# State-space stage of a hybrid decoder step: where the decode rows, the group's normalisation and the next group's last convolution stand in a group's tail

## The chip, the core and the metric

One core of a Trainium2 chip runs the whole kernel in one launch. The metric is the device time of that launch in microseconds (us); for profiles one execution is recorded with every instruction's start and length. Engines: PE (TensorE: matmuls and transposes), DVE (VectorE), ACT (ScalarE), POOL (GpSimd), SP (which only starts transfers).

## The reference, cut to what matters

The kernel computes one decoder layer for a prompt of 1024 tokens and eight single-token samples; together they are 1032 columns of every activation. The part that changes is the Mamba-2 mixer, 8 groups of 4 heads with one B and one C vector of 128 each:

```python
xbc, ssm_buf_new = causal_dwconv(xbc, ssm_buf, ssm_conv_w)      # 4 taps
xbc = jax.nn.silu(xbc + ssm_conv_b)
...
def step(S, inp):                                                # over chunks; here 8 of 128 tokens
    y_off = einsum('blgs,bgrps,bgrl->blgrp', Cc_i, S, din)
    S = S * dch + einsum('blgs,bgrl,blgrp->bgrps', Bc_i, dout, xdt_i)
y_b = (y + ssm_D * xs) * silu(z)
y_b = rmsnorm(y_b per group of 256 channels, ssm_norm_w)
```

The eight samples run the same recurrence for one token each, from a state of their own.

## The kernel before, in words

The state-space stage takes the eight groups g one after the other (`body(g, ...)` on each engine; the first and the last, on ACT the last two, are written out and the others are a hardware loop). While PE works on group g it also makes the projections of group g+1. This is the **fill**: `bcxz(g + 1, a, z)` issues k-steps a to z of 144, each of three 128x344 matmuls (L1034 to L1036: high part by high, low by high, high by low). Eight k-steps make a third of a 128x1032 tile in a bank of 0 to 2, which ACT copies out (`evac`, L1904 for the four tiles of B, x, x, C, L1907 for the two z tiles). The weights come from a slab: ACT rounds the high part (`high_weights`, L1641), POOL subtracts it (L3039), and PE waits for POOL before the first k-step of a tile. `SFILL` says how many k-steps follow each step of group g.

On group g PE runs in this order: the last input rows (`rw`, L1361), transposes of B (`tb`, L1366) and of x (`tx`, L1371), sample rows (`t8`, L1376) and products of C and B (`cb`, L1379), then the recurrence over 8 chunks (`scan0` to `scan7`), the final state (`fs`, L1409), the decode rows `bb0, bb1, cc0, cc1` (L1415: each spreads four of eight rows of B or C over 128 partitions, an operand with eight rows), the rest of the fill (16 k-steps, `norm`), the sum of squares of the decode outputs (`n8`, L1422) and the transposes of the outputs (`to0` to `to3`, L1429), which wait for ACT to have scaled them (`ys_ready`, L2052). Banks 3 to 7 are handed round in the order of a list (`snames`); `taken` waits until a bank's reader is done.

DVE does the recurrence's elementwise work, the decode products (L2712 to L2721), the decode outputs and their squares (L2723 to L2725), the reciprocal of the group's root mean square (`srn`, L2727), the decode norm (L2730, L2733) and empties the output transposes (L2738). Beside this it convolves group g+1: tile u in four steps (u, i), i = 0 at L2225 and the three others at L2229 and L2231, then ACT's tanh of tile u (`stanh`, L1915), then `mix` u (L2567, tanh plus one times the tile), which PE's transposes of group g+1 wait for (`sx_ready`: mix0 for tb, mix1 and mix2 for tx, mix3 for t8 and cb). A table says after which step each piece stands:

```python
"scan6": [(2, 3)], "scan7": [(3, 0), (3, 1), (3, 2), (3, 3), "mix2"], "end": ["mix3"]}
```

A new body starts on DVE with a copy of the group's decay rows (`shs`, L2601), which ACT's first `decays` (L1939 eight times, then L1943) waits for; after it come `conv_columns` (L2554 to L2556), the scaled inputs out of the tx banks (L2618), the sample inputs, the two mixes of z (L2573), the skip terms, which are the last readers of the tx banks (L2640), and the masking of cb.

Of the kernel before, what the change touches and what calls it, by code (L numbers as in the profile page):

```python
# [11 lines left out]
P = 128  # L12
# [71 lines left out]
def hybrid_step(nc, io):  # L84
# [40 lines left out]
    with ExitStack() as ctx:  # L125
# [401 lines left out]
        snames = ["rw"] + ["tb0", "tb1", "tx0", "tx1", "tx2", "tx3", "t8", "cb0", "cb1"]  # L527
        for c in range(NC):
            snames += [(f"su{c}", 5 + c % 2), (f"y{c}", 3 + c % 2)] + ([(f"tz{c // 2}", 7)] if c % 2 else [])
        snames += [("fs", 7), "bb0", "bb1", "cc0", "cc1", "n8", "to0", "to1", "to2", "to3"]  # L530
# [442 lines left out]
        def _(pe):  # L973
# [376 lines left out]
            def body(g, more):  # L1350
# [33 lines left out]
                for c in range(NC):  # L1384
# [21 lines left out]
                    fill(f"scan{c}")  # L1406
                taken(G, "su7", g)
                hand(G, "fs", g, lambda bk: (
                    pe.transpose(bk[:, i * P:(i + 1) * P], cols(SST[0], i), ident[:, :]) for i in range(2)))  # L1409
                fill("fs")  # L1410
                pe.wait_ge(bc8_ready, g + 1)
                for part_, name in enumerate(("bb", "cc")):
                    for j in range(2):
                        hand(G, f"{name}{j}", g, lambda bk, j=j, part_=part_: (
                            pe.matmul(cols(bk, i), ident[0:NB, 4 * j + i:4 * j + i + 1].broadcast_to([NB, P]),  # L1415
                                      bc8[:, part_ * P:(part_ + 1) * P], start=True, stop=True) for i in range(4)))
                fill("decode")
                if more:
                    fill("norm")
                pe.wait_ge(y8sq_ready, g + 1)  # L1420
# [178 lines left out]
        def _(act):  # L1599
# [392 lines left out]
            def body(g, first, more, then):  # L1992
# [14 lines left out]
                if not more:  # L2007
                    memory_squares()
                    memory_rows()
                act.wait_ge(shs_ready, g + 1)  # L2010
                decays(g, 0)
                evac("tb")
# [9 lines left out]
                for c in range(NC):  # L2022
                    evac(f"scan{c}")
# [8 lines left out]
                for c in range(NC - 2, NC):  # L2032
                    squares(g, c)
                act.wait_ge(srw_stored, 96 * g + 96)
# [5 lines left out]
                evac("fs")  # L2040
                if then:
                    high_weights((6 * g, W_SSM + 12))
                if more:
                    stanh(g + 1, 3)
                act.wait_ge(ysq_ready, NC * g + NC)
                act.activation(ssq, ssq, ACT.Sqrt, scale=1.0 / (2 * P), bias=eps[:, :]).then_inc(yroot_ready, 1)
                evac("decode")
                move(G, "n8", g, r8[:, 0:NB], lambda bk: bk[:, 0:NB], ACT.Sqrt, scale=1.0 / (2 * P), bias=eps[:, :])
                act.wait_ge(yrn_ready, g + 1)
                for c in range(NC):  # L2050
                    part_ = yt[:, 2 * P * c:2 * P * (c + 1)]
                    act.activation(part_, part_, ACT.Copy, scale=srn[:, c:c + 1]).then_inc(ys_ready, 1)  # L2052
# [1170 lines left out]
```

## Time and profile before

| | |
|---|---|
| median of three runs | 3505.74 us (3505.01 to 3505.9) |
| the profiled execution's own time | 3503.55 us |
| its span in the trace | 3501.8 us |
| PE busy | 3342.1 us, 95% of the span |
| DVE, ACT, POOL busy | 1696.7, 1024.4, 967.9 us |
| mean granted PE clock | 0.968 of full speed |

The state-space groups stand at about 1263 to 2090 us of the span; a steady group takes 105.6 us, from one group's first cb matmul to the next one's. Groups 1 to 6 are the loop's. All times below are taken from the group whose tail begins at 1634 us, and from the head of the next group up to its cb matmuls at 1683.63 us. The time over 3342.1 us is the time in which no matmul ran, and a busy PE can still be one at half clock.

### The profile page before, as it was taken

Reading aid. Unit: us, or ns where it says so; the run is one execution under the profiler, and the core shown is the slowest. Engines: PE = TensorE matmul, PEld = TensorE weight load, DVE = VectorE, ACT = ScalarE, POOL = GpSimd, SP = SyncE. Lnnn points to the kernel's source line nnn. Section 1 sums busy time; section 2 is a strip of 40 time slices with the busy share of each in tenths; the row PEclk is TensorE's granted clock in tenths of the full one; section 3 lists DMA queues with packets and bytes.
Section 4 is the critical chain, followed back from the end, with each engine's and each line's share of the span. In section 5 each row is a group of like instructions: output and inputs, shape, how many; then the busy total and the mean of one; then the engine's idle time right before and its main releaser. Section 6 shows DMA issues by size and latency. Waiting matters only on the chain.

```text
span 3501.8 us, 55140 instructions
## 1 busy us (share of the span) xinstructions
PE 3342.1 (95%) x21375; PEld 3191.1 (91%) x21375; DVE 1696.7 (48%) x2656; ACT 1024.4 (29%) x2240; POOL 967.9 (28%) x438
## 2 busy tenths in 40 slices
PE   8899999999999999999999899999899999999998
PEld 7899999998899999899999778999658999999998
DVE  5766566666300367878777833141342242323133
ACT  5344334344311244443444522031231110101010
POOL 3221122222121221111111102224324444444452
PEclk9999999999999999999999999999889999999999
DMA  4111101111222223322322354223121111111111
GB/s 134 50 45 44 43 24 49 43 49 38 94 83 78 85 67 81 86 75 73 92 84 80 96 191 165 64 97 102 60 103 42 49 42 48 42 48 48 47 43 67
DMA packets 339221, 249.59 MB, mean 71 GB/s; under 512 B 13652, under 2 KB 320413, under 8 KB 339029
## 3 DMA queue, kind: packets, MB, share of 16 engines
q1 hardware_dynamic: 323310, 228.32, 21.7%
q10 hardware_dynamic: 15792, 19.60, 1.6%
q8 instruction: 84, 1.38, 0.2%
q14 instruction: 35, 0.29, 0.0%
HBM read 201.57 MB, written 46.78 MB: 71 GB/s over the span
## 4 chain that ended last, share of the span: by engine, by line
PE 75%; DVE 14%; issue 4%; ACT 4%; DMA 1%; POOL 1%; DVEq 0%; ACTq 0%; SPq 0%; POOLq 0%
PE psum L1490 9%; PE psum L1492 9%; PE psum L1491 9%; PE psum L1034 8%; PE psum L1036 8%; PE psum L1035 8%; PE psum L1168 4%; PE psum L1344 2%; PE psum L1346 2%; PE psum L1345 2%; DVE arena L2229 2%; PE psum L1159 1%; PE psum L1552 1%; PE psum L1304 1%; PE psum L1526 1%
## 5 line engine op out<-in xcount | busy, mean ns | idle before, releaser
L1034 PE MATMUL psum<-xh,whe 128*128 128x344 f32 x2304 | 776.9, 337 | 0.5 <-issue 0.5
L1035 PE MATMUL psum<-xl,whe 128*128 128x344 f32 x2304 | 743.3, 323 | 0.0
L1036 PE MATMUL psum<-xh,wle 128*128 128x344 f32 x2304 | 743.2, 323 | 0.0
L3039 POOL TENSOR_TENSOR wle<-slab,whe 128x1024 fp32r<-128x1024 f32 x104 | 256.8, 2470 | 1449.7 <-ACT whe L1641 1449.7
L1034 PEld LDWEIGHTS psum<-xh,whe 128*128 128x128 f32 x2304 | 441.3, 192 | 4.6 <-issue 2.5
L1035 PEld LDWEIGHTS psum<-xl,whe 128*128 128x128 f32 x2304 | 441.6, 192 | 0.6
L1036 PEld LDWEIGHTS psum<-xh,wle 128*128 128x128 f32 x2304 | 439.2, 191 | 0.0
L3131 POOL TENSOR_SCALAR wparts<-slab 128x1024 fp32r<-128x1024 f32 x80 | 221.9, 2774 | 500.0 <-POOLq L68 500.0
L1490 PE MATMUL psum<-at,wparts 128*128 128x344 f32 x960 | 309.7, 323 | 4.0 <-DVE r L2948 4.0
L1492 PE MATMUL psum<-at,wparts 128*128 128x344 f32 x960 | 308.2, 321 | 0.0
L1491 PE MATMUL psum<-xlow,wparts 128*128 128x344 f32 x960 | 306.2, 319 | 0.0
L1491 PE MATMUL psum<-r,wparts 128*128 128x344 f32 x768 | 247.0, 322 | 0.0
L1490 PE MATMUL psum<-hB,wparts 128*128 128x344 f32 x768 | 245.6, 320 | 0.0
L1492 PE MATMUL psum<-hB,wparts 128*128 128x344 f32 x768 | 244.9, 319 | 0.0
L3132 POOL TENSOR_TENSOR wparts<-slab,wparts 128x1024 fp32r<-128x1024 f32 x80 | 207.7, 2596 | 6.7
L1607 ACT ACTIVATE arena<-psum 128x512 f32<-128x512 f32 (+6 forms) x240 | 111.0, 485 | 332.1 <-PE psum L1175 173.9
L1490 PEld LDWEIGHTS psum<-at,wparts 128*128 128x128 f32 x960 | 182.1, 190 | 5.4 <-DVE r L2948 5.1
L2172 ACT ACTIVATE arena<-psum 128x344 f32 (+1 forms) x96 | 43.6, 454 | 484.1 <-PE psum L1492 484.1
L1492 PEld LDWEIGHTS psum<-at,wparts 128*128 128x128 f32 x960 | 182.2, 190 | 0.0
L1491 PEld LDWEIGHTS psum<-xlow,wparts 128*128 128x128 f32 x960 | 180.0, 188 | 0.0
L2461 DVE TENSOR_TENSOR arena<-arena,psum 128x512 f32<-128x512 f32 x144 | 99.1, 688 | 121.0 <-PE psum L1168 119.8
L2229 DVE SCALAR_TENSOR_TENSOR arena<-arena,tables 128x1024 f32<-128x1024 f32 x96 | 148.1, 1542 | 4.3 <-DVE arena L2692 1.5
(420 smaller groups left out, 6579.9 us busy)
## 6 DMA issues: line engine op xcount, KB each, us to landing
slab<-in_w_in_dram SPq DMA_DIRECT2D x96, 512.0 KB, 3.9
arena<-d_rows SPq DMA_DIRECT2D x40, 512.0 KB, 5.6
slab<-in_w_ff_up_dram SPq DMA_DIRECT2D x32, 512.0 KB, 3.9
slab<-in_w_ff_down_dram SPq DMA_DIRECT2D x32, 512.0 KB, 3.7
out_dram<-arena SPq DMA_DIRECT2D x24, 512.0 KB, 4.5
arena<-in_state_ssm_dram SPq DMA_DIRECT2D x16, 512.0 KB, 6.2
d_yb<-arena SPq DMA_DIRECT2D x16, 512.0 KB, 4.5
slab<-in_w_ssm_up_dram SPq DMA_DIRECT2D x16, 512.0 KB, 3.7
```

The costliest lines, as they stand in the source:

```text
L1034: pe.matmul(out, w_hi, a_hi, start=(k == 0), stop=False)
L1035: pe.matmul(out, w_hi, a_lo, start=False, stop=False)
L1036: mm = pe.matmul(out, w_lo, a_hi, start=False, stop=(k == KT - 1))
L1168: pe.matmul(cols(bk, i), cols(Pp, 4 * j + i), cols(src, 4 * j + i), start=True, stop=True) for i in range(4)))
L1490: pe.matmul(out, w_hi, x_hi, start=(k == 0), stop=False)
L1491: pe.matmul(out, w_hi, x_lo, start=False, stop=False)
L1492: mm = pe.matmul(out, w_lo, x_hi, start=False, stop=(k == KT - 1))
L1607: act.activation(dst, src(got(plan, name, it)), func, **kw).then_inc(bank_taken[plan.bank(name)], 1)
L2229: dve.scalar_tensor_tensor(out=y[:, 0:T], in0=x[:, i:i + T], scalar=col[:, 24 + i:25 + i], in1=y[:, 0:T], op0=ALU.mult, op1=ALU.add)
L3039: pool.tensor_tensor(rounded(wle[slot]), slab[slot][:, :], whe[slot], ALU.subtract).then_inc(wlo_ready, 1)
L3131: do(pool.tensor_scalar(rounded(wh[slot]), slab[slot][:, :], 1.0, None, ALU.mult))
L3132: pool.tensor_tensor(rounded(wl[slot]), slab[slot][:, :], wh[slot], ALU.subtract).then_inc(w_split, 1)
```

## The change

It moves work among a group's last steps and into the next group's first. **PE**, in all groups but the last: the 16 k-steps that followed scan7 and fs are cut into four runs of four, each behind one of bb0, bb1, cc0, cc1; fs comes after them. Banks are handed round anew (rw in bank 7, the transposes after it in other banks). **DVE**: scan7 has no pieces beside it any more, so the decode products follow the recurrence at once; the reciprocal for the group's norm stands between the bb and the cc products; mix2 and (3, 0) stand after the decode outputs; the output banks are emptied right after that; the decode norm and then the three taps (3, 1) to (3, 3) come behind; mix3 of the next group is done in the next body, behind the copies. **ACT**: the root for the norm stands before scan7's copy, the outputs are scaled before n8's root, and tanh 3 of the next group is done in the next body, behind its first decays (in the last body before the memory rows).

```diff
-        snames = ["rw"] + ["tb0", "tb1", "tx0", "tx1", "tx2", "tx3", "t8", "cb0", "cb1"]
+        snames = [("rw", 7)] + ["tb0", "tb1", "tx0", "tx1", "tx2", "tx3", "t8", "cb0", "cb1"]
         for c in range(NC):
             snames += [(f"su{c}", 5 + c % 2), (f"y{c}", 3 + c % 2)] + ([(f"tz{c // 2}", 7)] if c % 2 else [])
-        snames += [("fs", 7), "bb0", "bb1", "cc0", "cc1", "n8", "to0", "to1", "to2", "to3"]
+        snames += [("fs", 7)] + [(f"{n}{j}", 3 + 2 * i + j) for i, n in enumerate(("bb", "cc")) for j in range(2)] \
+            + [("n8", 7)] + [(f"to{p}", 3 + p) for p in range(4)]
         ssm_plan = Banks(gdn_plan.next_base(GH_N), snames)
...
                             pe.transpose(cols(bk, i), cols(zs[i % 2], c - 1 + i // 2), ident[:, :]) for i in range(4)))
-                    fill(f"scan{c}")
-                taken(G, "su7", g)
-                hand(G, "fs", g, lambda bk: (
-                    pe.transpose(bk[:, i * P:(i + 1) * P], cols(SST[0], i), ident[:, :]) for i in range(2)))
-                fill("fs")
+                    if c < NC - 1:
+                        fill(f"scan{c}")
+
+                def spread_rows(part_, j):
+                    hand(G, f"{('bb', 'cc')[part_]}{j}", g, lambda bk: (
+                        pe.matmul(cols(bk, i), ident[0:NB, 4 * j + i:4 * j + i + 1].broadcast_to([NB, P]),
+                                  bc8[:, part_ * P:(part_ + 1) * P], start=True, stop=True) for i in range(4)))
+
+                def final_state():
+                    taken(G, "su7", g)
+                    hand(G, "fs", g, lambda bk: (
+                        pe.transpose(bk[:, i * P:(i + 1) * P], cols(SST[0], i), ident[:, :]) for i in range(2)))
+
                 pe.wait_ge(bc8_ready, g + 1)
-                for part_, name in enumerate(("bb", "cc")):
-                    for j in range(2):
-                        hand(G, f"{name}{j}", g, lambda bk, j=j, part_=part_: (
-                            pe.matmul(cols(bk, i), ident[0:NB, 4 * j + i:4 * j + i + 1].broadcast_to([NB, P]),
-                                      bc8[:, part_ * P:(part_ + 1) * P], start=True, stop=True) for i in range(4)))
-                fill("decode")
                 if more:
+                    first = sfills(f"scan{NC - 1}")[0]
+                    for i in range(4):
+                        spread_rows(i // 2, i % 2)
+                        bcxz(g + 1, first + 4 * i, first + 4 * i + 4)
+                    final_state()
                     fill("norm")
+                else:
+                    fill(f"scan{NC - 1}")
+                    final_state()
+                    fill("fs")
+                    for i in range(4):
+                        spread_rows(i // 2, i % 2)
+                    fill("decode")
                 pe.wait_ge(y8sq_ready, g + 1)
...
                 if not more:
+                    stanh(g, 3)
                     memory_squares()
...
                 decays(g, 0)
+                if more and not first:
+                    stanh(g, 3)
                 evac("tb")
...
                 for c in range(NC):
-                    evac(f"scan{c}")
+                    if c < NC - 1:
+                        evac(f"scan{c}")
                     if more and c in (0, 2, 5):
...
                     squares(g, c)
+                act.wait_ge(ysq_ready, NC * g + NC)
+                act.activation(ssq, ssq, ACT.Sqrt, scale=1.0 / (2 * P), bias=eps[:, :]).then_inc(yroot_ready, 1)
+                evac(f"scan{NC - 1}")
+                if more:
+                    evac("fs")
                 act.wait_ge(srw_stored, 96 * g + 96)
...
                                   ).then_inc(stf_stored, 16)
-                evac("fs")
+                if not more:
+                    evac("fs")
                 if then:
                     high_weights((6 * g, W_SSM + 12))
-                if more:
-                    stanh(g + 1, 3)
-                act.wait_ge(ysq_ready, NC * g + NC)
-                act.activation(ssq, ssq, ACT.Sqrt, scale=1.0 / (2 * P), bias=eps[:, :]).then_inc(yroot_ready, 1)
-                evac("decode")
-                move(G, "n8", g, r8[:, 0:NB], lambda bk: bk[:, 0:NB], ACT.Sqrt, scale=1.0 / (2 * P), bias=eps[:, :])
                 act.wait_ge(yrn_ready, g + 1)
...
                     act.activation(part_, part_, ACT.Copy, scale=srn[:, c:c + 1]).then_inc(ys_ready, 1)
+                evac("decode")
+                move(G, "n8", g, r8[:, 0:NB], lambda bk: bk[:, 0:NB], ACT.Sqrt, scale=1.0 / (2 * P), bias=eps[:, :])
                 evac("norm")
                 if more:
-                    stanh(g + 1, 4)
-                    stanh(g + 1, 5)
+                    for u in range(4, 6):
+                        stanh(g + 1, u)
                 else:
...
                         "scan3": [(1, 3), "mix0"], "scan4": [(2, 0)], "scan5": [(2, 1), (2, 2), "mix1"],
-                        "scan6": [(2, 3)], "scan7": [(3, 0), (3, 1), (3, 2), (3, 3), "mix2"], "end": ["mix3"]}
-
-            def body(g, more):
+                        "scan6": [(2, 3)], "norm": ["mix2", (3, 0)], "end": [(3, 1), (3, 2), (3, 3)]}
+
+            def body(g, first, more):
                 def beside(step):
...
                 dve.tensor_copy(shx, dtx[:, bass.ds(g * 34, 34)]).then_inc(shx_ready, 1)
+                if not first:
+                    mix(g, 3)
                 if more:
...
                         do(dve.tensor_tensor(part, part, stmp, ALU.add))
+                dve.wait_ge(yroot_ready, g + 1)
+                dve.reciprocal(srn, ssq).then_inc(yrn_ready, 1)
                 for j in range(2):
...
                 dve.tensor_tensor(sq8, y8, y8, ALU.mult).then_inc(y8sq_ready, 1)
-                dve.wait_ge(yroot_ready, g + 1)
-                dve.reciprocal(srn, ssq).then_inc(yrn_ready, 1)
-                beside("end")
-                taken(G, "n8", g)
-                do(dve.reciprocal(r8[:, NB:2 * NB], r8[:, 0:NB]))
-                dve.wait_ge(ysq_ready, NC * g + NC)
-                for q in range(2):
-                    dve.scalar_tensor_tensor(out=yo8[q], in0=y8[:, q * NB:(q + 1) * NB], scalar=snw[:, q:q + 1],
-                                             in1=r8[:, NB:2 * NB], op0=ALU.mult, op1=ALU.mult)
+                beside("norm")
                 for p in range(4):
...
                     give(G, f"to{p}", ins)
+                taken(G, "n8", g)
+                do(dve.reciprocal(r8[:, NB:2 * NB], r8[:, 0:NB]))
+                dve.wait_ge(ysq_ready, NC * g + NC)
+                for q in range(2):
+                    ins = dve.scalar_tensor_tensor(out=yo8[q], in0=y8[:, q * NB:(q + 1) * NB], scalar=snw[:, q:q + 1],
+                                                   in1=r8[:, NB:2 * NB], op0=ALU.mult, op1=ALU.mult)
+                do(ins)
                 for p in range(4):
...
                 dve.sem_inc(yb_ready, 1)
-
-            body(0, True)
+                beside("end")
+
+            body(0, True, True)
             with dve.Fori(1, SG_N - 1) as g:
-                body(g, True)
-            body(SG_N - 1, False)
+                body(g, False, True)
+            body(SG_N - 1, False, False)
             dve.drain().then_inc(phase_done, 1)
```

On DVE, the end of the first group, from the last products of the decode outputs on: before, mix 3 (L2567) and the decode norm stand ahead of the eight output evictions (L2738).

```order
L2724 TENSOR_TENSOR tables<-tables 128x16
L2725 TENSOR_TENSOR tables<-tables 128x16
L2727 RECIPROCAL tables<-tables 128x8
L2567 SCALAR_TENSOR_TENSOR arena<-arena 128x1032
L2730 RECIPROCAL tables<-tables 128x8
L2733 SCALAR_TENSOR_TENSOR arena<-tables 128x8 x2
L2738 TENSOR_SCALAR arena<-psum,tables 128x256 x8
```

The same place of the changed kernel, whose line numbers have moved: L2750 is the square of the decode outputs, L2588 a mix, L2246 step 0 of a convolution, L2755 the evictions, L2759 and L2762 the decode norm, L2250 and L2252 a tap.

```order
L2750 TENSOR_TENSOR tables<-tables 128x16
L2588 SCALAR_TENSOR_TENSOR arena<-arena 128x1032
L2246 TENSOR_SCALAR arena<-arena,tables 128x1032
L2755 TENSOR_SCALAR arena<-psum,tables 128x256 x8
L2759 RECIPROCAL tables<-tables 128x8
L2762 SCALAR_TENSOR_TENSOR arena<-tables 128x8 x2
L2250 SCALAR_TENSOR_TENSOR arena<-arena,tables 128x1024
L2252 SCALAR_TENSOR_TENSOR arena<-tables,arena 128x8
```

The mix ahead of the evictions is now mix2, with the next tile's step 0 behind it; the taps that follow (three pairs, one is shown) are the last thing in the body. On DVE the start of a loop body, before: the copies of decay rows, norm weights and sample rows, then the convolution's columns.

```order
L2601 COPY shs<-tables 128x128
L2602 REGISTER_ALU
L2603 ISA
L2603 COPY tables<-vt 128x2
L2604 ISA
L2604 COPY tables<-dtx 128x34
L19 REGISTER_ALU
L2554 ISA
L2554 COPY tables<-tables 128x29
```

And of the changed kernel, where L2622 is the copy of the decay rows and L2575 the first of the columns:

```order
L2622 COPY shs<-tables 128x128
L2623 REGISTER_ALU
L2624 ISA
L2624 COPY tables<-vt 128x2
L2625 ISA
L2625 COPY tables<-dtx 128x34
L2587 REGISTER_ALU
L2588 SCALAR_TENSOR_TENSOR arena<-arena 128x1032
L19 REGISTER_ALU
L2575 ISA
L2575 COPY tables<-tables 128x29
```

Mix3 stands between the last copy and the columns, with a wait (L2587) for ACT's tanh. On ACT, the same body: the copies of tb (L1607), the first decays, a third of a tile and the next high weights, before:

```order
L1607 ACTIVATE arena<-psum 128x512
L1935 REGISTER_ALU
L1939 ACTIVATE arena<-arena,shs 128x128 x8
L1943 ACTIVATE arena<-arena 128x1024
L1898 REGISTER_ALU
L1904 ACTIVATE arena<-psum 128x344
L1640 ISA
L1641 ACTIVATE whe_52<-slab 128x1024
```

And of the changed kernel, with the decays at L1954 and L1958, the tanh at L1930 and the high weights at L1656:

```order
L1622 ACTIVATE arena<-psum 128x512
L1950 REGISTER_ALU
L1954 ACTIVATE arena<-arena,shs 128x128 x8
L1958 ACTIVATE arena<-arena 128x1024
L1928 REGISTER_ALU
L19 REGISTER_ALU
L1930 ACTIVATE arena<-arena 128x1032
L1913 REGISTER_ALU
L1919 ACTIVATE arena<-psum 128x344
L1655 ISA
L1656 ACTIVATE whe_52<-slab 128x1024
```

The tanh that mix3 waits for stands behind the decays, and ahead of the high weights that PE's next tile needs.

## Rows read from the trace of the kernel before

**Rows 1.** Page, part 1: busy time, share of the span, instructions of each engine.
```profile
PE 3342.1 (95%) x21375; PEld 3191.1 (91%) x21375; DVE 1696.7 (48%) x2656; ACT 1024.4 (29%) x2240; POOL 967.9 (28%) x438
```
**Rows 2.** PE timeline of a tail: start, us, engine, line, operation, tile, [idle before <-releaser].
```profile
1634.41 0.32 PE L1035 MATMUL psum<-xl,whe 128*128 128x344 f32 x1
...
1637.86 0.31 PE L1036 MATMUL psum<-xh,wle 128*128 128x344 f32 x1
...
1642.79 4.86 PE L1415 MATMUL psum<-tables,ident 8*128 8x128 f32 x32
...
1658.97 0.61 PE L1422 MATMUL psum<-tables,ones 128*128 128x8 f32 x4 [1.48 <-DVE tables L2725]
```
**Rows 3.** DVE timeline of the same tail, 1636 to 1661 us.
```profile
1636.83 0.41 DVE L2682 TENSOR_TENSOR arena<-arena,psum 128x256 f32<-128x256 f32 x1
...
1638.82 0.82 DVE L2225 TENSOR_SCALAR arena<-arena,tables 128x1032 f32<-128x1032 f32 x1 [0.24 <-ACT arena L1907]
...
1643.92 1.23 DVE L2567 SCALAR_TENSOR_TENSOR arena<-arena 128x1032 f32<-128x1032 f32 x1
1645.39 0.69 DVE L2712 TENSOR_TENSOR arena<-psum,tables 128x512 f32<-128x512 f32 x1 [0.24 <-DVE arena L2567]
1646.12 1.79 DVE L2715 TENSOR_TENSOR arena<-arena 128x512 f32<-128x512 f32 x1
...
1658.66 0.17 DVE L2725 TENSOR_TENSOR tables<-tables 128x16 f32<-128x16 f32 x1
...
1660.28 0.20 DVE L2730 RECIPROCAL tables<-tables 128x8 f32<-128x8 f32 x1 [0.22 <-DVE arena L2567]
```
**Rows 4.** DVE timeline from the output evictions into the next group's head.
```profile
1663.54 1.73 DVE L2738 TENSOR_SCALAR arena<-psum,tables 128x256 f32<-128x256 f32 x4 [0.37 <-PE psum L1429]
1666.32 0.23 DVE L2601 COPY shs<-tables 128x128 f32 x1 [1.06 <-remote]
...
1674.50 4.87 DVE L2618 TENSOR_TENSOR arena<-psum,shs 128x512 f32<-128x512 f32 x8 [6.71 <-PE psum L1371]
...
1679.92 2.38 DVE L2573 SCALAR_TENSOR_TENSOR arena<-arena 128x1032 f32<-128x1032 f32 x2
...
1682.88 2.48 DVE L2640 TENSOR_TENSOR arena<-psum,dcol 128x512 f32<-128x512 f32 x4 [0.30 <-DVE tables L2635]
```
**Rows 5.** PE timeline, the head's cb products.
```profile
1683.63 2.05 PE L1379 MATMUL psum<-arena 128*128 128x128 f32 x16
```
**Rows 6.** ACT timeline: a tanh of the convolution, and the head's first decays.
```profile
1612.86 1.05 ACT L1915 ACTIVATE arena<-arena 128x1032 f32<-128x1032 f32 x1
...
1670.80 2.45 ACT L1939 ACTIVATE arena<-arena,shs 128x128 f32<-128x128 f32 x8
1673.28 1.06 ACT L1943 ACTIVATE arena<-arena 128x1024 f32<-128x1024 f32 x1
```
**Rows 7.** POOL timeline: low weights in the tail and in the next head.
```profile
1644.45 2.91 POOL L3039 TENSOR_TENSOR wle<-slab,whe 128x1024 fp32r<-128x1024 f32 x1 [15.01 <-ACT whe L1641]
1675.72 2.40 POOL L3039 TENSOR_TENSOR wle<-slab,whe 128x1024 fp32r<-128x1024 f32 x1 [28.36 <-ACT whe L1641]
```
**Rows 8.** Windows: length, busy (count) PE PEld DVE ACT POOL, granted clock, DMA.
```profile
1647.70:1652.10 4.40, 4.40 (x16) 4.40 (x17) 4.11 (x7) 0.28 (x1) 0.00 (x0) 0.50 0.00 0
...
1661.00:1665.80 4.80, 4.44 (x23) 3.67 (x22) 3.48 (x8) 4.77 (x10) 0.00 (x0) 0.65 0.00 1
```
**Rows 9.** Last group's decode rows: PE, then DVE, by timeline.
```profile
2059.65 3.83 PE L1415 MATMUL psum<-tables,ident 8*128 8x128 f32 x32
...
2060.91 0.69 DVE L2712 TENSOR_TENSOR arena<-psum,tables 128x512 f32<-128x512 f32 x1 [7.14 <-PE psum L1415]
...
2072.91 0.17 DVE L2725 TENSOR_TENSOR tables<-tables 128x16 f32<-128x16 f32 x1
```
**Rows 10.** DVE timeline, tail of group 6 into the head of group 7.
```profile
1974.58 0.17 DVE L2725 TENSOR_TENSOR tables<-tables 128x16 f32<-128x16 f32 x1
...
1988.14 0.17 DVE L2629 RECIPROCAL mrn<-mstat 128x2 f32<-128x2 f32 x1 [0.50 <-ACT mstat L1958]
```

## The prediction

> **What bounds the kernel now.** The page's busy shares come first: PE computes for 3342.1 of 3501.8 us [rows 1], so an edit on another engine pays only where PE stands still or runs slow. The tail of a state-space group is such a place. In PE's timeline [rows 2] the dense matmuls end 1.48 us before the sum of squares of the decode outputs (L1422) starts, and DVE released it. DVE's timeline [rows 3] shows why: from 1638.82 us DVE works without a gap through the last convolution and mix2 (to 1645.39), the decode products and the squares (1658.66 + 0.17 = 1658.83). After that mix3 and the decode norm stand ahead of the evictions. The windows show a second cost: behind the decode rows PE runs 16 matmuls in 4.40 us at a granted clock of 0.50, and in the output transposes it stands at 0.65 [rows 8]; a clock of 0.50 is the lower of the two levels, 1.2 GHz. This costs PE time that it had to spare there, since DVE was later still. In the next head the roles change: DVE waits 6.71 us for PE's x transposes at 1674.50 [rows 4], and 9.13 us later PE starts the cb products at 1683.63 [rows 5]. So a gain in the tail must pass PE's fill, the new tanh-mix chain and DVE's x work before it counts. I therefore follow one boundary up to cb, whose position repeats from group to group.
>
> **The tail, PE.** A matmul at full clock starts every (1637.86 - 1634.41)/22 = 0.157 us [rows 2], a k-step of three costs 0.472. From about 1634.3 the new order has 32 k-steps (15.1 us), the 32 decode-row matmuls, fs and a short wait. The decode rows cost 4.86 us in this tail [rows 2] and 3.83 in the last group [rows 9]; I take 3.83, because dense work is now between them, and keep the other for the rivals. bb1 goes into y7's bank, which DVE leaves at 1637.24 [rows 3], 0.2 after PE wants it. With 0.3 for fs PE is done at 1634.3 + 15.1 + 3.8 + 0.3 + 0.2 = 1653.7. The sum of squares and the first transposes need about 1.0 more (0.61 for the one [rows 2], an estimate of 0.4 for the other): outputs from 1654.6 on.
>
> **The tail, DVE.** 1638.82 to 1645.39 leaves: 6.57 us. From bb to the squares the last group, with nothing beside it, takes 2073.08 - 2060.91 = 12.17 us [rows 9]; here it took 13.44, mostly one L2715 with 1.79 instead of 0.69, beside POOL's low weights from 1644.45 to 1647.36 [rows 3, 7]. The Trainium skill, "SBUF — State Buffer", section "SBUF: two separate sides", says that a DVE operation with two SBUF inputs and a GpSimd one reading SBUF hold an exclusive lock, whoever starts first, for its whole instruction. This trace agrees (1.79 against 0.69 us); by that rule the sum only changes if a low-weights operation lands on a critical two-input operation, which is rival B.
>
> With the small reciprocal added the squares end at 1638.8 + 12.2 + 0.1 = 1651.1, or 7.7 earlier. mix2 with its settling (1645.39 - 1643.92 = 1.47) and (3, 0) (0.82) [rows 3] come next, so DVE reaches the evictions at 1653.4 and waits 1.2 for PE. The tail becomes PE's. ACT's scaling is ahead of it: its reciprocal now comes before the cc products, so about 1652. Two halves of evictions at 1.73 [rows 4]: 1658.1. Decode norm, one reciprocal of 0.20, two like it and 0.22 to settle [rows 3]: 1658.9. Three taps, 1643.92 less the end of (3, 0) at 1638.82 + 0.82, 4.28 [rows 3]: 1663.2. The loop's turn, 1.06 [rows 4]: 1664.2.
>
> **The head.** shs is copied by 1664.5, 2.05 earlier than 1666.55 [rows 4]. Then a chain stands that had been spread out: ACT's decays, 1673.28 + 1.06 - 1670.80 = 3.54 us [rows 6], tanh 1.05 [rows 6], mix3 1.47 with its settling, and three column copies of about 0.17 each (like L2725 [rows 3]), 0.5: 1664.5 + 3.5 + 1.05 + 1.45 + 0.5 = 1671.0. There DVE can begin the x work, 3.5 before 1674.50. PE's x transposes are ready near 1670 by its own work (some 4.4 us earlier than in 1674.50's row, since the tail's outputs start that much earlier), so they no longer hold DVE; what is late next is mix3. Nothing in the 9.13 us that follow has changed, so cb starts at 1680.1: **-3.5 us**.
>
> **What is lost on the way.** PE gets ahead of DVE by this and stands still in the head. High weights 7 are now behind decays, tanh and a copy on ACT, hence POOL's low weights (2.40 [rows 7]) end near 1673.0 and PE, ready at about 1670.5, waits some 2.4 us; ahead of cb it waits some 3.3. Does the granted clock fall after such a wait? In rows 8 it is low around the waits of the old tail. The nearest price is the 0.50 stretch: 16 matmuls in 4.40 us where 16 × 0.157 = 2.5 would do, a loss of 1.9. The bounds are 0 and 1.9; since part of it would fall into the wait for cb, I take the middle, 0.95. That leaves **-2.6** per head.
>
> **The sum.** Six heads are in the loop (groups 1 to 6): -15.6. In the head of group 7 tanh comes before the memory rows: taps end 1663.2, tanh 1664.3, mix3 behind the copies 1666.2, the x work and its small operations 1679.92 - 1674.50 = 5.4 [rows 4]: 1671.6 for the memory rows' reciprocal (L2629), which stood 1988.14 - 1974.75 = 13.4 us behind the squares before [rows 10], that is at 1658.83 + 13.4 = 1672.2: half a microsecond, which I count as nothing. Group 7's own tail keeps its PE order: nothing. Costed at nothing are also ACT's reordered copies and the state's transfer (ACT stands idle for most of a tail, and if its scaling were 1.7 later it would only meet PE at 1653.7), the changed banks, and tanh 3 going behind an Exp rather than ahead of a root. 3503.55 - 15.6 = 3488 in terms of the profiled execution, which lies 2.2 below the median shown, so 3505.74 - 15.6 = **3490**.
>
> **The rivals.**
> A, the sum above: 3490, its own range 3479 (no clock loss, a shorter wait for tanh) to 3500. Chance 0.52.
>
> B, the same time: the delayed high weights 7 push the next low weights, and those of 8, against DVE. If one blocks the second z mix (L2573, two SBUF inputs, 1.19 us of the 2.38; new place 1671.0 + 5.4 + 1.2 = 1677.6 [rows 4]) it costs up to 2.4 [rows 7]. Low weights 8 I expect at about 1678: the 16 k-steps behind the x transposes, 16 × 0.472 = 7.6 us, end near 1676.7, and ACT's copy and rounding follow. With it goes nearly the full clock loss: -3.5 + 2.4 + 1.7 = +0.6 in each of six heads, 3509. For it: DVE's 1.79 in rows 3. Against: the order of the two requests would have to turn. Chance 0.20.
>
> C, slower: the decode rows pull PE down to 0.50 although k-steps stand between them. One low stretch cost (4.86 - 3.83) + 1.9 = 2.9 us [rows 2, 8, 9]; it was free, as DVE was late. Now PE sets the tail, and each microsecond delays the outputs. Two such stretches, 5.8, turn -2.6 into +3.2: 6 × 3.2 = +19, and up to +3 in the last head: 3528. It decides from 2.6 us lost in a tail. For it: the 0.50 window stands right behind these rows [rows 8]. Against: the last group ran the same 32 in 3.83 us [rows 9]. Chance 0.10.
>
> D, a larger gain: tanh and mix3 are hidden, for instance because decays on ACT start earlier than I think, and DVE starts x work when PE has it, near 1666.5; cb at 1675.6, -8.0 per head: 3458. Against: decays need shs, and tanh stands behind them. Chance 0.08.
>
> E, it does little: the chain of decays, tanh and mix3 takes some 3 us more than I add up (a copy on ACT ahead of it, settling, the lock of rows 3 and 7 on mix3, whose inputs are both in SBUF), so that DVE starts the x work near 1674 as before: 3500 to 3507. Chance 0.10.
>
> **How the numbers follow.** The likeliest is A, 3490. D (0.08) and C (0.10) may stay outside; the range takes in A, B and E with the bounds of the clock: 3472 to 3512; A alone 3479 to 3500. A measurement of this kernel can tell about 0.2%, 7 us, from no change: faster is below 3499, slower above 3513. Faster: nearly all of A, D, a little of E, 0.60. Same: most of B and E, a rest of A, 0.28. Slower: C and an edge of B, 0.12.
>
> **What the changed profile would show.** Right: the decode rows in four runs of eight with dense matmuls between at a clock near 1.0; the squares about 7.7 us earlier; DVE waiting for PE about 1 us ahead of the evictions; DVE idle for some 4 us in the head with ACT's tanh as the releaser of mix3; cb 2 to 4 us earlier from group to group in groups 2 to 6, 102 to 103 us each. Wrong: a clock near 0.5 in the interleaved stretch (C); L2573's second mix at 2.4 us or more beside low weights (B); no idle time ahead of mix3 (D); a PE wait for low weights 7 of far more than 2.4 us, which would also push tb's and tx's transposes behind it and with them everything up to cb.

## The result, and the profile after

The changed kernel takes 3532.23 us (median of four, 3527.84 to 3537.65) against 3505.82 for the kernel before: a ratio of 1.0074, 95% interval 1.0057 to 1.0092. It is 26 us slower; 16 us faster was forecast, so the range (3472 to 3512) misses it and the direction is wrong. The profiled execution took 3527.84 us against 3503.55.

The page's first part shows the engine totals, answering to [rows 1]: PE computes for 5 us less than before, while the span is 24 us longer (3526.1 us against 3501.8). So PE stands still for longer.

```profile
PE 3336.8 (95%) x21375; PEld 3185.7 (90%) x21375; DVE 1720.2 (49%) x2656; ACT 1023.6 (29%) x2240; POOL 975.9 (28%) x438
```

DVE works 23.5 us more (1720.2 against 1696.7) with the same 2656 instructions, so some of them must have become slower. Which ones, the DVE timeline shows for the tail and head that answer to [rows 3, 4]; PE's cb products ahead of this stretch start at 1583.2 and the next ones at 1692.92.

```profile
1645.25 0.69 DVE L2715 TENSOR_TENSOR arena<-arena,psum 128x512 f32<-128x512 f32 x1 [0.19 <-DVE arena L2709]
...
1658.37 0.18 DVE L2750 TENSOR_TENSOR tables<-tables 128x16 f32<-128x16 f32 x1
...
1659.94 2.57 DVE L2246 TENSOR_SCALAR arena<-arena,tables 128x1032 f32<-128x1032 f32 x1 [0.24 <-DVE arena L2588]
1664.68 3.22 DVE L2755 TENSOR_SCALAR arena<-psum,tables 128x256 f32<-128x256 f32 x8 [2.17 <-PE psum L1444]
...
1672.95 0.23 DVE L2622 COPY shs<-tables 128x128 f32 x1
...
1677.81 1.23 DVE L2588 SCALAR_TENSOR_TENSOR arena<-arena 128x1032 f32<-128x1032 f32 x1 [3.98 <-ACT arena L1930]
1679.41 2.16 DVE L2575 COPY tables<-tables 128x29 f32 x1 [0.36 <-DVE arena L2588]
...
1681.66 4.86 DVE L2641 TENSOR_TENSOR arena<-psum,shs 128x512 f32<-128x512 f32 x8
...
1687.06 4.53 DVE L2594 SCALAR_TENSOR_TENSOR arena<-arena 128x1032 f32<-128x1032 f32 x2
...
1692.18 2.48 DVE L2663 TENSOR_TENSOR arena<-psum,dcol 128x512 f32<-128x512 f32 x4 [0.31 <-DVE tables L2658]
```

Three instructions are too long for their size: step 0 of a convolution with 2.57 us (0.82 in [rows 3]), a copy of 29 columns with 2.16, and the two z mixes with 4.53 together (2.38 in [rows 4]). POOL's timeline, answering to [rows 7], has its three low weights at just these places:

```profile
1659.06 2.89 POOL L3064 TENSOR_TENSOR wle<-slab,whe 128x1024 fp32r<-128x1024 f32 x1 [21.07 <-ACT whe L1656]
1679.16 2.37 POOL L3064 TENSOR_TENSOR wle<-slab,whe 128x1024 fp32r<-128x1024 f32 x1 [17.20 <-ACT whe L1656]
1687.21 3.29 POOL L3064 TENSOR_TENSOR wle<-slab,whe 128x1024 fp32r<-128x1024 f32 x1 [5.68 <-ACT whe L1656]
```

The first costs nothing, since DVE then waits 2.17 us for PE at the evictions. The two others stand on the way to cb. That low weights 7 meet the column copy is no accident; ACT's timeline, answering to [rows 6], shows that both hang on the same tanh:

```profile
1673.29 2.45 ACT L1954 ACTIVATE arena<-arena,shs 128x128 f32<-128x128 f32 x8 [1.65 <-DVE shs L2622]
1675.77 1.06 ACT L1958 ACTIVATE arena<-arena 128x1024 f32<-128x1024 f32 x1
1676.73 1.05 ACT L1930 ACTIVATE arena<-arena 128x1032 f32<-128x1032 f32 x1
1677.69 0.43 ACT L1919 ACTIVATE arena<-psum 128x344 f32<-128x344 f32 x1
1678.02 1.06 ACT L1656 ACTIVATE whe<-slab 128x1024 fp32r<-128x1024 f32 x1
```

The tanh releases mix3 on DVE (1.23 us and 0.36 to settle), and on ACT a copy and the rounding follow, after which POOL starts: 1.35 us behind mix3's start, 0.25 ahead of the column copy, in every loop head. PE's timeline shows what comes of it, answering to [rows 2, 5]:

```profile
1641.69 1.15 PE L1412 MATMUL psum<-tables,ident 8*128 8x128 f32 x8
...
1663.57 0.51 PE L1437 MATMUL psum<-tables,ones 128*128 128x8 f32 x4
...
1681.66 0.42 PE L1035 MATMUL psum<-xh,whe 128*128 128x344 f32 x1 [1.41 <-POOL wle L3064]
...
1685.53 0.38 PE L1377 MATMUL psum<-ident,arena 128*8 128x128 f32 x2
...
1692.92 3.78 PE L1380 MATMUL psum<-arena 128*128 128x128 f32 x16 [7.01 <-DVE arena L2663]
```

In the tail PE no longer waits for the squares. It waits 7.01 us ahead of cb, for the skip terms, and the cb products behind the wait take 3.78 us instead of 2.05. The windows (length, busy and count of PE, PEld, DVE, ACT, POOL, granted clock, DMA) answer to [rows 8]: a tail at full clock, one with a low stretch, that low stretch by itself, the head with the wait, the low stretch in it, and all from cb to the last recurrence step:

```profile
1425.30:1447.00 21.70, 21.70 (x142) 20.29 (x142) 20.18 (x32) 9.74 (x24) 2.41 (x1) 1.00 0.20 56
...
1641.00:1664.00 23.00, 23.00 (x141) 21.57 (x140) 20.00 (x32) 9.80 (x23) 2.89 (x1) 0.93 0.21 51
...
1642.80:1646.20 3.40, 3.40 (x13) 3.34 (x12) 2.90 (x9) 2.03 (x6) 0.00 (x0) 0.50 0.00 0
...
1686.00:1701.00 15.00, 8.08 (x43) 8.08 (x44) 13.15 (x20) 4.64 (x12) 3.29 (x1) 0.77 0.10 23
...
1690.60:1697.40 6.80, 4.48 (x20) 4.48 (x21) 5.39 (x10) 0.00 (x0) 0.00 (x0) 0.50 0.00 0
...
1583.60:1645.30 61.70, 60.84 (x383) 59.43 (x383) 48.66 (x74) 16.06 (x37) 13.07 (x5) 0.94 0.17 51
```

In the kernel before, the stretch from cb to the last recurrence step ran at 1.00:

```profile
1578.00:1637.90 59.90, 58.85 (x390) 57.73 (x390) 49.24 (x74) 20.35 (x46) 14.48 (x6) 1.00 0.25 68
```

In the changed kernel the clock falls to the lower level (0.50) during the wait, at 1690.6, and stays there until 1697.4, 4.5 us into the cb products and what follows them. The tail has a second low stretch, from 1642.8 to 1646.2. It stands right behind the first eight decode rows (L1412 at 1641.69), while the low stretch of the head before lies 60 us back.

One table holds the stretches of one transition (from the cb of group 3 to that of group 4) for all kernels of this study. Each is the difference between the starts of two instructions in the timelines: cb's first product, the last z product on DVE (tz), the first matmul of the squares' sum (n8), the first eviction (ev), the shs copy, the first x product on DVE (tx), the next cb. "Sum" is the whole, from cb to cb.

| | cb to tz | tz to n8 | n8 to ev | ev to shs | shs to tx | tx to cb | sum |
|---|---|---|---|---|---|---|---|
| before | 59.9 | 21.1 | 2.5 | 4.9 | 8.2 | 9.1 | 105.6 |
| changed | 62.0 | 18.3 | 1.1 | 8.3 | 8.7 | 11.3 | 109.7 |
| e1_gate | 59.7 | 16.8 | 1.1 | 8.3 | 6.9 | 9.1 | 101.9 |
| e2_tanh_first | 59.6 | 16.8 | 1.1 | 8.3 | 3.3 | 9.3 | 98.4 |
| e3_slot | 59.6 | 16.8 | 1.1 | 8.3 | 6.3 | 6.5 | 98.6 |
| e4_rows_together | 61.1 | 20.6 | 2.1 | 8.4 | 9.2 | 11.3 | 112.6 |
| f1_rows_alone | 59.9 | 22.0 | 3.3 | 4.4 | 7.1 | 9.1 | 105.8 |
| f2_mix_stays | 59.7 | 16.8 | 1.1 | 11.6 | 1.4 | 11.8 | 102.4 |
| f3_gate8 | 61.3 | 16.8 | 1.1 | 8.3 | 8.7 | 9.1 | 105.3 |
| f4_tanh_and_gate | 59.7 | 18.3 | 1.1 | 8.3 | 2.9 | 9.1 | 99.4 |

From the first to the last cb the kernel before takes 1994.9 - 1263.3 = 731.6 us, the changed one 2018.4 - 1262.0 = 756.4. The difference of 24.8 us is the whole loss: 21.0 in the six transitions of the loop and 3.8 in the last one. The tail of the table's transition (tz to n8) is one with a low stretch. Four of the changed kernel's seven tails have one, and take 18.3 us three times and 21.3 once; the three others take 16.8 to 16.9.

### The profile page after: what moved, and what is told of

Same layout as the page of the kernel before. It is cut to its first block, busy times and chain, and to the rows that moved or that the text cites. A ratio compares the mean times of both kernels' runs of the same rounds, so it can differ in the third digit from the quotient of the medians.

```text
span 3526.1 us, 55143 instructions
## 1 busy us (share of the span) xinstructions
PE 3336.8 (95%) x21375; PEld 3185.7 (90%) x21375; DVE 1720.2 (49%) x2656; ACT 1023.6 (29%) x2240; POOL 975.9 (28%) x438
## 4 chain that ended last, share of the span: by engine, by line
PE 78%; DVE 12%; issue 4%; ACT 4%; POOL 1%; DMA 1%; DVEq 0%; ACTq 0%; SPq 0%; POOLq 0%
PE psum L1505 9%; PE psum L1035 9%; PE psum L1507 8%; PE psum L1506 8%; PE psum L1037 8%; PE psum L1036 8%; PE psum L1169 4%; PE psum L1345 2%; PE psum L1347 2%; PE psum L1346 2%; DVE arena L2250 2%; PE psum L1305 1%; PE psum L1160 1%; PE psum L1567 1%; PE psum L1541 1%
## 5 line engine op out<-in xcount | busy, mean ns | idle before, releaser
L3064 POOL TENSOR_TENSOR wle<-slab,whe 128x1024 fp32r<-128x1024 f32 x104 | 265.2, 2550 | 1463.3 <-ACT whe L1656 1463.3
L1035 PEld LDWEIGHTS psum<-xh,whe 128*128 128x128 f32 x2304 | 439.9, 191 | 16.9 <-issue 12.4
L2193 ACT ACTIVATE arena<-psum 128x344 f32 (+1 forms) x96 | 43.5, 453 | 481.7 <-PE psum L1507 481.7
L1506 PEld LDWEIGHTS psum<-r,wparts 128*128 128x128 f32 x768 | 144.5, 188 | 0.0
```

The source lines that it names most:

```text
L1035: pe.matmul(out, w_hi, a_hi, start=(k == 0), stop=False)
L1506: pe.matmul(out, w_hi, x_lo, start=False, stop=False)
L3064: pool.tensor_tensor(rounded(wle[slot]), slab[slot][:, :], whe[slot], ALU.subtract).then_inc(wlo_ready, 1)
```

## The experiments

The theory after reading the traces (**L**): POOL's low weights 7 and 8 block DVE's column copy and second z mix, 2.0 and 2.15 us a head; PE's wait grows by both, and the clock falls behind it. Rivals: the decode rows among dense steps cost PE the time (**I**); the chain of decays, tanh and mix3 sets the head, whatever POOL does (**T**).

### e1_gate: POOL waits, nothing else

```diff
                 for index in range(7, 11):
                     if more:
+                        if index == 7:
+                            pool.wait_ge(scw_ready, g + 2)
+                        if index == 8:
+                            pool.wait_ge(z_ready, 2 * g + 2)
                         low_weights((6 * g, W_SSM + index))
```

> The changed kernel, with GpSimd held back in two places: low weights 7 wait until the convolution's column copies are done, low weights 8 until both z mixes are done. No order on any engine changes. Theory L (VectorE's column copy, 2.16 us instead of 0.2, and second z mix, the pair 4.53 us instead of 2.38, are blocked by these two GpSimd operations): both are back at 0.2 and 2.4 us, cb comes about 4.1 us earlier in each of six heads, PE's wait ahead of it falls from 7.0 to about 3 us, and if the clock then stays up another 1.5 to 1.9 us per group follow: 3496 to 3508 us. Rival I (the decode rows among the dense steps cost PE the time): nothing of this is touched, 3525 to 3532. Rival T (the tanh behind the decays sets the head whatever GpSimd does): mix3 stays at 4.9 us behind the shs copy, and less than 2 us per head are won, 3520 to 3530.

Measured: 3488.72 us, ratio to the kernel before 0.9952 (0.9935 to 0.9968); 43.5 us less than the changed kernel. DVE's timeline of a head:

```profile
1661.70 0.18 DVE L2575 COPY tables<-tables 128x29 f32 x1 [0.36 <-DVE arena L2588]
...
1667.56 2.38 DVE L2594 SCALAR_TENSOR_TENSOR arena<-arena 128x1032 f32<-128x1032 f32 x2
```

POOL's timeline, in which low weights 7 now start behind the copies:

```profile
1662.38 2.36 POOL L3064 TENSOR_TENSOR wle<-slab,whe 128x1024 fp32r<-128x1024 f32 x1 [18.61 <-DVE tables L2577]
1670.43 2.37 POOL L3064 TENSOR_TENSOR wle<-slab,whe 128x1024 fp32r<-128x1024 f32 x1 [5.68 <-ACT whe L1656]
```

The window from cb to the last recurrence step, with its clock back at 1.00:

```profile
1569.40:1629.10 59.70, 58.84 (x389) 57.22 (x390) 48.88 (x73) 20.11 (x47) 15.46 (x6) 1.00 0.20 53
```

Both operations have their old length. Two waits, with no order changed on any engine, turn 26 us lost into 17 won, so the two blocked operations and what follows from them are the cause; T does not explain this, and I at most a part of it. The time lies below the 3496 to 3508 that were expected. In the table 1.8 us come from shs to tx and 2.2 from tx to cb, and from the clock 2.3 (cb to tz) and, in this transition, 1.5 in the tail. Over all seven transitions the profiled executions differ by 44.1 us: 23.7 in the two blocked stretches, 12.8 from cb to tz, and 7.7 in the tails, where e1 has one low stretch and the changed kernel four. That the locks cause the tails' part is not shown.

The second wait of the edit does not bind: in all six heads ACT's high weights release low weights 8 (as at 1670.43), later than both z mixes. With low weights 7 held, PE waits 2.15 to 2.57 us for them (1.3 to 1.6 in the changed kernel), and low weights 8 come late enough by themselves.

### e2_tanh_first: tanh 3 ahead of the decays on ACT

```diff
-                act.wait_ge(shs_ready, g + 1)
-                decays(g, 0)
                 if more and not first:
                     stanh(g, 3)
+                act.wait_ge(shs_ready, g + 1)
+                decays(g, 0)
```

> The changed kernel, with tanh 3 ahead of the next group's first decays on ScalarE instead of behind them. Theory T (decays ahead of tanh, 3.5 us, are what makes DVE late): mix3 stands about 1.5 us behind the shs copy instead of 4.9, column copies and z mixes then lie ahead of GpSimd's low weights and are not blocked, cb is bound by PE, some 7 us earlier than now, and with the clock up again 8 to 9: 3475 to 3490 us, below the kernel before. Theory L alone (only the two blocked operations count): the shift takes VectorE out of their way as well, so about 4 to 6 us per head, 3496 to 3508. Rival I (decode rows among dense steps): 3520 or more.

Measured: 3470.67 us, 0.9893 (0.9876 to 0.9909), a little below what T gave and far below L alone. The wait ahead of mix3 has almost gone, and the column copies behind it meet nothing:

```profile
1647.89 1.23 DVE L2588 SCALAR_TENSOR_TENSOR arena<-arena 128x1032 f32<-128x1032 f32 x1 [0.41 <-ACT arena L1930]
1649.49 0.18 DVE L2575 COPY tables<-tables 128x29 f32 x1 [0.36 <-DVE arena L2588]
```

The shs copy to tx takes 3.3 us instead of 6.9 with POOL held (e1). So T names a real cost as well, 3.5 us a head, but one that the prediction had in its sum; it does not make the changed kernel slower than the one before (e1).

### e3_slot: columns and z mixes where DVE waits for the tanh

```diff
+                if more:
+                    conv_columns(g + 1)
+                mix(g, 4)
+                mix(g, 5)
...
                 if not first:
                     mix(g, 3)
-                if more:
-                    conv_columns(g + 1)
```

(The z copies move along; the same lines behind the sample inputs are gone.)

> The changed kernel, with the column copies, both z mixes and the z copies moved ahead of mix3 on VectorE, into the 4 us in which it waits for tanh 3. ScalarE's order stays. Theories L and T: columns and z mixes run beside no GpSimd operation (0.5 and 2.4 us), mix3 stays at 4.9 us behind the shs copy, the x work follows at once, and cb comes near 15.7 - 2.9 = 12.8 us behind the shs copy instead of 20.0, unless PE is later (then about 13.5): 3478 to 3495 us. Rival I: 3520 or more, since PE's tail is not touched.

Measured: 3468.77 us, 0.9894 (0.9878 to 0.9911). The z mixes fill the wait, which shrinks from 3.98 to 0.82 us:

```profile
1647.66 2.38 DVE L2594 SCALAR_TENSOR_TENSOR arena<-arena 128x1032 f32<-128x1032 f32 x2
...
1651.14 1.23 DVE L2588 SCALAR_TENSOR_TENSOR arena<-arena 128x1032 f32<-128x1032 f32 x1 [0.82 <-ACT arena L1930]
```

shs to cb takes 12.8 us, as worked out beforehand; the time as a whole lies below the 3478 to 3495 that were expected. e2 and e3 reach the same period by different ways (98.4 and 98.6): there PE, which waits only 1.2 to 1.6 us in a head for low weights 7, bounds it.

### e4_rows_together: the decode rows in one run again

In the changed kernel PE's branch for `more` becomes that of the last group, with `fill("norm")` behind it.

> The changed kernel, with PE's decode rows in one run of 32 behind scan7's and fs's dense steps again, as before the change; the rest stays changed. Rival I (the interleaving costs the time): the outputs' evictions come 1 us earlier or more and the clock loses nothing in the tail, 3505 to 3525 us. Theories L and T: VectorE now waits some 5 us for the decode rows behind scan7, its 12.2 us of decode products then end later than PE's dense work, the evictions come 1 to 3 us later, the head stays as it is: 3535 to 3555.

Measured: 3553.31 us, 1.0135 (1.0118 to 1.0152), 21 us more than the changed kernel. DVE's timeline behind scan7, where it has nothing left to do and waits:

```profile
1665.59 0.69 DVE L2729 TENSOR_TENSOR arena<-psum,tables 128x512 f32<-128x512 f32 x1 [5.40 <-PE psum L1412]
```

PE's timeline beside it, with the 32 decode rows:

```profile
1664.40 3.83 PE L1412 MATMUL psum<-tables,ident 8*128 8x128 f32 x32
```

I falls as the cause: the interleaving saves time here, although low clock stretches stand behind the first eight rows in some tails.

### f1_rows_alone: only the interleaving, on the kernel before

Of the diff only the bank list and PE's part are applied.

> The kernel before, with only the part on PE: decode rows among the 16 dense steps, fs behind them, and the new hand-out of banks. VectorE and ScalarE keep their old order. Theory L with the prediction's reading of the tail (VectorE is late there, 21.1 us from its last recurrence step to the sum of squares): PE only waits longer for the squares, no change, 3500 to 3512. Rival I (interleaving itself costs or gains PE time, for instance by the clock): outside of that, above 3515 or below 3495.

Measured: 3506.57 us, 1.0003 (0.9994 to 1.0013). PE's sum of squares waits longer, for DVE's squares of the decode outputs:

```profile
1657.78 1.02 PE L1437 MATMUL psum<-tables,ones 128*128 128x8 f32 x4 [5.11 <-DVE tables L2740]
```

So with DVE's old order the interleaving gives nothing (f1), and DVE's new order without the interleaving waits for the rows (e4). Whether the new order alone would lose against the kernel before is not shown, since e4 has the blocked operations in it too.

### f2_mix_stays: the moved mix back in its group

```diff
-  ... "end": [(3, 1), (3, 2), (3, 3)]}
+  ... "end": [(3, 1), (3, 2), (3, 3), "mix3"]}
...
-                    for u in range(4, 6):
+                    for u in (4, 5, 3):
                         stanh(g + 1, u)
```

(and without the mix and the tanh in the next body.)

> The changed kernel, with tanh 3 and mix3 back in the old group's body, behind the last taps; interleaved decode rows and early evictions stay. VectorE then waits for the tanh once, about 2.6 us, ahead of the shs copy, but the chain from there to the x work is about 1.6 us instead of 8.7, and GpSimd's low weights 7, some 5 us behind the shs copy, fall beside the x work, which reads PSUM. Theory L (the locks and the chain behind the moved mix cost what the tail gains): evictions to x work 12.5 us instead of 17.0, period some 6 us shorter with the clock, 3480 to 3498. If the moved mix is itself a gain: 3515 or more.

Measured: 3491.16 us, 0.9957 (0.9940 to 0.9973). Evictions to tx take 13.0 us instead of 17.0, but PE then waits 3.8 us for low weights 7. These fall beside the x work, whose 4.87 us stay, and hold up a small operation at its end, 1.43 us against 0.22 the next time in DVE's timeline:

```profile
1670.79 1.43 DVE L2640 TENSOR_SCALAR tables<-arena,tables 128x8 f32<-128x8 f32 x1
...
1672.21 0.22 DVE L2640 TENSOR_SCALAR tables<-arena,tables 128x8 f32<-128x8 f32 x1
```

POOL's timeline there:

```profile
1669.85 2.35 POOL L3059 TENSOR_TENSOR wle<-slab,whe 128x1024 fp32r<-128x1024 f32 x1 [20.08 <-ACT whe L1656]
```

So the other parts of the change gain without the moved mix. The move is what led into the two costly locks.

### f3_gate8: only low weights 8 held

e1's second wait alone.

> The changed kernel, with GpSimd's low weights 8 alone held until both z mixes are done; low weights 7 still meet the column copy. Theory L with prices that add: the z mixes' 2.15 us in six heads, 3532 - 13 = 3519, if PE's wait of then about 5 us still lowers the clock behind it; 3505 to 3510 if the clock stays up. If the blocked z mix cost nothing of its own: 3528 to 3535.

Measured: 3516.78 us, 1.0032 (1.0021 to 1.0043), 15.5 less than the changed kernel. Five heads gain the z mix's price, 5 x 2.15 = 10.8, and the clock gives little back (cb to tz is still 61.3, PE's wait ahead of cb 4.86). The rest of e1's 43.5 came with low weights 7 and the shorter wait. The sixth, the head of group 6, gains nothing, because the held operation met what came next, the z copies of 8 columns in DVE's timeline:

```profile
1900.36 2.42 DVE L2658 COPY tables<-arena 128x8 f32<-128x8 f32 x2
```

POOL's timeline has, 0.04 us later:

```profile
1900.40 2.35 POOL L3064 TENSOR_TENSOR wle<-slab,whe 128x1024 fp32r<-128x1024 f32 x1 [7.99 <-DVE arena L2594]
```

A pair that takes 0.24 us otherwise took 2.42, and tx to cb was 11.3 us in that head.

### f4_tanh_and_gate: what was left of the waits

e2, with high weights 7 ahead of the decays, POOL's low weights 7 held for mix3 (`sx_ready`), the columns ahead of mix3, and in the last body the memory rows' squares and root ahead of tanh 3, their reciprocal ahead of mix3.

> The changed kernel with tanh 3 ahead of the decays, high weights 7 ahead of them too, GpSimd's low weights 7 held until mix3 is done, the column copies ahead of mix3, and in the last head the memory rows' squares and root ahead of tanh 3 and their reciprocal ahead of mix3. PE's wait for low weights 7 (1.3 us in each of six heads) and some 4 to 6 us of the 13.1 us wait in the last head go: 3470 - 8 - 5 = 3457, 3450 to 3464. If GpSimd now blocks VectorE elsewhere (the tx work's small operations, z mixes): 3470 or more.

Measured: 3469.13 us, 0.9909 (0.9884 to 0.9934): no better than e2 and e3, a miss. PE's wait for low weights 7 is gone (0.7 us is left, for DVE), but four of seven tails have a low clock stretch, each right behind the first eight decode rows (tz to n8 18.3 instead of 16.8). In the last head the one wait became two, in PE's timeline:

```profile
1947.64 3.67 PE L1292 MATMUL psum<-ident,arena 128*128 128x128 f32 x16 [7.96 <-ACT arena L1979]
...
1957.26 3.10 PE L1380 MATMUL psum<-arena 128*128 128x128 f32 x13 [5.52 <-DVE arena L2667]
```

Why the clock fell more often there is not settled.

## Why the prediction was wrong

**The tail was read rightly, a little too early.** PE sets it, and DVE waits for PE at the evictions (2.17 us; 1.2 predicted). The squares come 7.7 us earlier, as forecast: 1658.37 - 1645.25 = 13.1 behind the last recurrence step, against 20.8 before. The sum of squares was put 15.8 us behind that step and stands at 16.8 at full clock: eight decode rows take 1.15 us where they stand between dense steps, 4.6 for all instead of 3.8.

**The step that failed is "nothing in the 9.13 us that follow has changed", with the 0.5 us for the column copies ahead of it.** The chain shs, decays, tanh, mix3 was right (4.63 us from the copy's end to mix3, 4.55 predicted). But the column copies took 2.25 us and the stretch from tx to cb 11.3, because POOL's low weights 7 and 8 blocked one operation in each; with POOL held (e1) both are back at their old lengths. That is 4.0 us a head on average, put at nothing in the sum, against a gain of 3.5. The rule for it had been weighed in the prediction, cut to operations with two SBUF inputs, and the z mix was a rival with 0.20. The Trainium skill, "SBUF — State Buffer", section "Who interferes with whom", also lists copies and tensor-scalar operations, which can run in a two-port mode. The trace agrees: a copy with one input took 2.16 us, a tensor-scalar step 2.57; no row names the mode. And rival B's "against", that the order of two requests would have to turn, was guessed from distances of half a microsecond; with mix3 and low weights 7 released by one tanh the distance is fixed, and it was never worked out for the column copy. It takes only durations: on ACT a copy of 0.43 and the rounding of 1.06 behind the tanh, on DVE mix3 with 1.23 and 0.36 to settle. The prediction's own times already had the two together: low weights 7 end near 1673.0 and take 2.40, so they start near 1670.6, and the column copies were put at 1670.5 to 1671.0.

**The clock was mis-sized.** 0.95 us a head were allowed, bounds 0 and 1.9. With a wait of 7.0 us ahead of cb, where 3.3 had been expected, the stretch from cb to tz of a loop group became 1.4 to 2.8 us longer than in e1 (2.3 in the table). Without the locks it lost nothing there (59.7). The tails' low stretches, 1.6 us in three and 4.6 in one, had a price only under C. They do not follow from the head's wait in any way that is shown: in the eight kernels here with interleaved rows 18 of 56 tails have one, each starting within 1.6 us of the first of the eight rows, and e2, with no wait ahead of cb, has two, f4 four. Why some tails have it and others not stays open.

**With the locks gone the sum holds, in part by luck.** e1 measures 3488.72; the forecast was 3490. Per head it is -3.7 us in the table's transition and -3.2 on average over the six heads, one low tail included; the sum had -3.5 before the clock and -2.6 with it. Inside the sum two errors cancel: the evictions start 17.9 us behind the last recurrence step instead of 16.7, and from there to the x work it takes 15.2 instead of 16.4, among other things because the 1.06 us put down for the loop's turn did not come (the copy of shs follows the last tap without idle time). So the size of the gain was about right, and what it ran into was wrong.

**The last head** was put at nothing gained and took 3.8 us longer (99.9 to 103.7). Evictions to tx take 10.9 us instead of 4.6, since the taps and mix3 now stand there, and the evictions are earlier by less than that. But e1 has the same 10.9 and takes 100.1, so the forecast held but for the clock: the changed kernel loses 2.2 us more from cb to tz and 1.6 in the tail. PE's wait for the memory rows grew from 5.93 to 13.12 us, in e1 to 13.11.

**The rivals.** B named the mechanism and priced one lock of two. C came true in a small part: four of seven tails ran at the lower level behind the first eight decode rows, but only one lost more than the 2.6 us that C needed, and three ran at 1.00; most of the loss lies in the heads and behind them. E's longer chain did not come (4.63 against 4.55 us). Most of D's gain exists (e2, e3: 3470; D said 3458), once the tanh does not wait for the decays or the wait is filled.

## What to carry to other kernels

When work moves on one engine, lay the other engine's operations beside its new place by time, one by one: a 0.2 us copy took 2.2 us beside a GpSimd subtraction, and if both are released by the same instruction they meet in every round. Before giving up such a change, try a wait that puts the off-path operation a microsecond later; here it was worth 43.5 us. And order an engine's queue by who waits for each result: a tanh behind 3.5 us of decays that nobody needed yet cost 18 us more (e1 against e2).

## What the hardware showed that was not expected

Small copies with one SBUF input, of 29 and of 8 columns, took 2.16 us and, as a pair, 2.42 beside GpSimd's subtraction, instead of 0.18 and 0.24. The x products beside the same operation, with one input in PSUM, kept their length (4.87 us in f2). In the changed kernel each of PE's 7.0 us waits ends inside a stretch at the lower clock level (1.2 GHz) of 6.8 us, 10.2 in the first head. In e1 PE waits 2.15 to 2.57 us for low weights 7; four of six heads have a low stretch of 3.4 us right behind that, and there the wait ahead of cb is only 0.59 us; the two heads without one wait 2.13 and 2.23 us there. So this low stretch costs nothing: tx to cb is 9.1 us in all six heads, and DVE sets it.
